# The order of three things around the join of attention and convolution in a one-core decoder step

**Profiler page.** One profiled execution on the slowest core, in us unless ns is written; L12 is line 12 of the kernel. 1 busy time (PEld: TensorE's weight loads), 2 busy tenths in 40 slices (PEclk: granted clock), 3 DMA queues, 4 the chain that ended last, 5 costly groups with the idle time before them and its releaser, 6 DMA issues.

```text
span 815.1 us, 12139 instructions
## 1 busy us (share of the span) xinstructions
PE 707.2 (87%) x5001; PEld 536.0 (66%) x5001; DVE 318.0 (39%) x692; ACT 166.9 (20%) x323; POOL 120.9 (15%) x186
## 2 busy tenths in 40 slices
PE   2599999999999999999998899869999888877810
PEld 1299899889898989999992355555565455544500
DVE  2252323236868852322213655435333212212155
ACT  3152222211253432122200111111111100101011
POOL 2400002110032011000000000123233321212011
PEclk9999999999999999999999999869999989999965
DMA  9744466864245166221139711589999999999853
GB/s 300 309 168 169 156 258 235 308 241 146 78 150 186 54 268 202 90 78 57 48 104 361 314 52 78 187 311 386 411 418 416 412 418 416 417 416 416 344 215 144
DMA packets 39039, 198.41 MB, mean 243 GB/s; under 512 B 7302, under 2 KB 7486, under 8 KB 22968
## 3 DMA queue, kind: packets, MB, share of 16 engines
q1 hardware_dynamic: 30416, 175.52, 55.2%
q0 software_dynamic: 8352, 21.81, 7.6%
q10 hardware_dynamic: 216, 0.30, 0.2%
HBM read 188.47 MB, written 17.40 MB: 253 GB/s over the span
## 4 chain that ended last, share of the span: by engine, by line
PE 80%; DVE 6%; DMA 6%; issue 4%; ACT 2%; SPq 1%; POOL 0%; POOLq 0%; DVEq 0%
PE bank L1543 30%; PE bank L1788 16%; PE bank L1739 7%; PE bank L1807 7%; DMA arena<-in_w_in 5%; PE bank L1687 3%; PE bank L1777 2%; PE bank L1731 2%; PE bank L1684 2%; PE bank L1481 2%; PE bank L1579 2%; PE bank L1642 1%; PE bank L1705 1%; PE bank L1798 1%; ACT arena_b L960 1%
## 5 line engine op out<-in xcount | busy, mean ns | idle before, releaser
L1543 PE MATMUL bank<-h_parts,w_parts 128*128 128x260 f32 x2160 | 273.5, 286 | 1.1 <-DVE w_parts L1018 0.8
L1543 PEld LDWEIGHTS bank<-h_parts,w_parts 128*128 128x128 f32 x2160 | 263.8, 189 | 10.1 <-issue 8.5
L1788 PE MATMUL bank<-arena,arena_b 128*64 128x256 f32 x704 | 86.9, 402 | 14.9 <-issue 13.7
L1018 DVE TENSOR_TENSOR w_parts<-arena,w_parts 128x1024 fp32r<-128x1024 f32 x46 | 56.2, 1222 | 71.2 <-ACT w_parts L863 71.0
L1788 PEld LDWEIGHTS bank<-arena,arena_b 128*64 128x64 f32 x704 | 56.5, 144 | 38.9 <-issue 15.8
L1366 DVE TENSOR_TENSOR arena_b<-bank,arena_b 128x128 f32<-128x128 f32 x32 | 9.3, 292 | 133.8 <-ACT arena_b L966 130.7
L863 ACT ACTIVATE w_parts<-arena 128x1024 fp32r<-128x1024 f32 x46 | 48.4, 1052 | 55.9 <-DMA arena<-in_w_in 41.9
L1739 PE MATMUL bank<-arena,arena_b 128*128 128x512 f32 x128 | 58.6, 612 | 0.0
L805 POOL DMA_INDIRECT y_scratch<-arena_b x32 | 33.4, 1044 | 168.4 <-DVE arena_b L1387 157.2
L1788 PE MATMUL bank<-arena_b 128*64 128x256 f32 x320 | 41.8, 420 | 10.5 <-issue 9.6
L1807 PE MATMUL bank<-arena,arena_b 128*64 128x512 f32 x196 | 47.1, 593 | 0.8 <-DVE arena_b L1372 0.8
(11 more groups left out here) (286 smaller groups left out, 764.9 us busy)
## 6 DMA issues: line engine op xcount, KB each, us to landing
arena<-in_w_gate_up SPq DMA_DIRECT2D x44, 1024.0 KB
arena<-in_w_in SPq DMA_DIRECT2D x46, 512.0 KB, 4.6
arena<-in_w_ada SPq DMA_DIRECT2D x22, 1024.0 KB, 7.1
arena<-in_w_down SPq DMA_DIRECT2D x22, 1024.0 KB
arena_b<-in_w_gate_up SPq DMA_DIRECT2D x20, 1024.0 KB
arena_b<-in_w_down SPq DMA_DIRECT2D x15, 512.0 KB
arena_b<-in_x_prompt SPq DMA_DIRECT2D x8, 512.0 KB, 8.1
arena<-y_scratch SPq DMA_DIRECT2D x4, 1024.0 KB, 9.3
```

Source lines behind the costliest of these rows:

```text
L1018: dve.tensor_tensor(w_parts[:, n % 2, 1], ring[:, n % WRING], w_parts[:, n % 2, 0], ALU.subtract).then_inc(s_wlo, 1)
L1543: ins = pe.matmul(ps[s][:, 0:HALF], w_parts[:, n % 2, wp, k], h_parts[:, hp, k, s * HALF:(s + 1) * HALF], start=(k == 0 and hp == 1), stop ...
L1788: ins = pe.matmul(ps[2 + b][R * hh:R * hh + R, 0:2 * P], hTe[:, b, c * P + jj * R:c * P + jj * R + R], w_gu[slot][jj][:, c, :, hh * P:(hh ...
```

**Timings so far.**

| what | us |
|---|---|
| median of three runs | 815.16 (815.05 to 816.84) |
| the profiled execution's own time | 816.84 |
| its span | 815.1 |
| TensorE busy (matmul) | 707.2 (87%) |
| TensorE busy, 205 to 299 us | 92.09 of 94.00 |
| TensorE busy, 299 to 345 us | 46.00 of 46.00 |
| VectorE busy, 205 to 299 us | 68.85 |
| TensorE idle by name of what it waited for, 200 to 345 us | 1.3 on the fold, 0.6 on the sample scores |

**Task.**

```python
def _front(x, c, g_mix, w_ada, b_ada, w_in):
    ...
    h = _rmsnorm(x, g_mix) * (1 + scale1) + shift1
    q, k, v, b_gate, c_gate, u_in, gate_a, gate_b = jnp.split(h @ w_in, pts, axis=-1)
    ...
def _back(x, mods, o_attn, o_conv, gate_a, gate_b, ...):
    merged = jax.nn.sigmoid(gate_a) * (o_attn @ w_pa) + jax.nn.sigmoid(gate_b) * (o_conv @ w_pb)
    x = x + gate1 * (merged @ w_o)
    h = _rmsnorm(x, g_ffn) * (1 + scale2) + shift2
    return x + gate2 * _hier_moe(h, ...)
```

**Patch.**

`NEARLY` goes from `NCONV` + 3 to `NCONV` + 4, so that the list holds tile 33 (the second gate of block 1) too, and SyncE issues the loads of the two branch projections one tile later. The sample steps `turn_s`, `pv_s` and `join_s` come one iteration earlier in the list. `turn_u` comes after the last halves of the list instead of before them, and TensorE waits ahead of the join for all 17 copies instead of 16.

```diff
-NEARLY = NCONV + 3
+NEARLY = NCONV + 4
...
-            if i in (9, 10, 12, 13, 14):
-                plan.append({9: ("exp_s",), 10: ("norm_s",), 12: ("turn_s",), 13: ("pv_s",), 14: ("join_s",)}[i])
+            if 9 <= i < 14:
+                plan.append((("exp_s",), ("norm_s",), ("turn_s",), ("pv_s",), ("join_s",))[i - 9])
         plan.append(("pv", NS - 1))
+        more_halves(99, NEARLY)
         plan.append(("turn_u", len(batches)))
         batches.append(("u",))
-        more_halves(99, NEARLY)
...
             pe.wait_ge(s_wp, 32)
             pe.wait_ge(s_smo, 1)
-            pe.wait_ge(s_cp, NS)
+            pe.wait_ge(s_cp, len(batches))
             pe.wait_ge(s_o, H)
```

**Outcome.** Run time went up by 1.2%.

| what | before | after |
|---|---|---|
| median, us | 816.0 (815.05 to 817.09, 4 runs) | 825.87 (824.57 to 826.84, 4 runs) |
| ratio to before | | 1.0115, 95% interval 1.0101 to 1.0131 |
| span of the profiled execution, us | 815.1 | 823.4 |
| mean granted TensorE clock over the span | 0.944 | 0.939 |
| instructions | 12139 | 12139 |

The change made the kernel slower by 9.4 us by the ratio (816.0 x 0.0115), with 8.2 to 10.7 us as the interval. Over all runs, without two slow executions of the changed kernel (1057.82 and 2441.68 us), the medians are 816.63 us before (23 runs, 814.5 to 819.5) and 825.26 us after (19 runs, 823.83 to 827.48), which is 8.6 us apart. The forecast was 821.2 us and its range ended at 823.6 us.

A forecast was written before the change was run, and what follows sets the result against it. The prediction took TensorE to bound the kernel from the middle of attention to the join's end. Waits of 3.1 + 0.6 + 2.3 = 6.0 us on 815.2 us gave 821.2 us, range 818.8 to 823.6 us.

The forecast's parts named there:

- That TensorE bounds this part and the change can gain little: Middle of attention to the join's end: TensorE works without a break, no matmul is removed, so hardly any gain.
- A wait of 3.1 us ahead of the transposes of the sample probabilities: turn_s in attention: transposes ready at 275.87 us wait for VectorE's division, ending at 278.93 us; about 3.1 us.
- A wait of 0.6 us for the copy of the convolution state: turn_u, last step before the join: TensorE waits for its copy, which ends at 300.05 us; 0.6 us.
- A wait of 2.3 us for the first merge: Between projections of blocks 0 and 1: TensorE waits for the merge freeing their banks, 2.3 us that tile 33 hid.
- The branch weights could come late, by up to 3 us: Ahead of the join: loads asked for later, at about 307 us; counted as nothing, up to 3 us more possible.
- the missing 3 us: Loss left beyond the three new waits' 6.4 us; the forecast counted nothing for late weights, up to 3 us possible.
- the sum, 3.1 + 0.6 + 2.3 = 6.0 us: The waits at turn_s, turn_u's copy and the first merge, added to 815.2 us to give 821.2 us.
- That nothing later takes up the shift: Output projection, router and expert loads follow the merges, so the 6.0 us should be kept to the end.

**Why the prediction was wrong: the waits came where it put them, and cost more than their length.**

**The main cause of the loss.** The change puts TensorE's steps ahead of the results that they need, at three places where it had no break before (3.2, 0.9 and 2.3 us of waiting), and in the profiled execution the two longer waits are followed by matmuls at half clock. From the middle of attention to block 2 of the join the kernel took 69.17 us before and 79.33 us after. With transposes that nobody reads, 24 in the first long wait and 18 in the second, the waits were filled, the matmuls behind them ran at full clock, that stretch took 76.16 us, and the kernel took 1.0076 of the time before (1.0053 to 1.0098), not 1.0115 (1.0101 to 1.0131). So in these traces 3.2 us of the stretch's 10.2 us are the lowered clock, and 7.0 us are waiting and starting again. Over all runs, where the medians with and without the filling are 1.7 us apart and the single runs overlap, the share of the clock is less certain.

**That TensorE bounds this part and the change can gain little: right.** It was busy for all of 299 to 345 us before.

**A wait of 3.1 us ahead of the transposes of the sample probabilities: right.** TensorE waited 3.2 us for the division on VectorE. With the sample steps put back in their old places the wait was gone and the kernel took 1.0047 of before. The forecast stopped at the wait, though: the three transposes and 24 matmuls of the next half took 0.83 + 3.96 = 4.79 us after it, against 0.48 + 2.89 = 3.37 us before.

**A wait of 0.6 us for the copy of the convolution state: right in kind, short in size.** The copy's row is 0.59 us, TensorE stood for 0.9 us, as 0.25 us more passed between the end of the copy and the first matmul, and its first four matmuls then took 1.11 us, not 0.88. In the trace of a kernel with this part of the change alone the stretch grew by 1.14 us. Its whole time did not: 0.9987 of before, with 0.9971 to 1.0003 as interval.

**A wait of 2.3 us for the first merge: right.** It measured 2.3 us. With tile 33 (the second gate of block 1) back between the two projections, and the branch weights asked for earlier again, it was gone and the kernel took 1.0067 of before. Here too the matmuls behind it were left out of the forecast: 1.57 + 3.02 = 4.59 us after the wait, 0.88 + 1.75 = 2.63 us where there is none.

**The branch weights could come late, by up to 3 us: this did not happen.** The larger load landed in 11.7 us, where it had taken 17.1. It was issued at 308.67 us and so landed only about 0.6 us or less before the copy of the convolution state ended (320.98 us). The profile puts the 1.14 us that TensorE's weight loader stood ahead of the join down to this load, but with turn_u alone moved, the load issued at 292.7 us and landed by some 310 us, it stood for the same 1.14 us. So the missing 3 us, which the forecast had put there as a risk, came from somewhere else.

**The step that failed** is the sum, 3.1 + 0.6 + 2.3 = 6.0 us, in which a wait of TensorE costs its own length and nothing more. The trace of before held the missing term: ahead of the output projection TensorE waits 2.3 us for the last merge, and the first 16 matmuls behind it took 8.73 us, the next like them 7.06. Windows of 1 us in the kernel before show the end of that wait and what follows it (columns: stretch, its length, busy time and count of TensorE matmul, TensorE weight load, VectorE, ScalarE, GpSimd, then granted TensorE clock, DMA share, GB/s):

```profile
429.00:430.00 1.00, 0.03 (x1) 0.03 (x2) 0.97 (x3) 0.00 (x0) 0.00 (x0) 1.00 1.09 209
430.00:431.00 1.00, 1.00 (x2) 0.21 (x3) 0.96 (x2) 0.00 (x0) 0.00 (x0) 0.64 0.79 299
431.00:432.00 1.00, 1.00 (x2) 0.14 (x1) 0.97 (x2) 0.00 (x0) 0.00 (x0) 0.50 0.99 397
...
433.00:434.00 1.00, 1.00 (x3) 0.23 (x2) 0.97 (x2) 0.00 (x0) 0.00 (x0) 0.66 1.02 418
434.00:435.00 1.00, 1.00 (x3) 0.18 (x2) 0.20 (x1) 0.00 (x0) 0.00 (x0) 1.00 0.84 332
```

Had the forecast added 1.7 us (8.73 - 7.06) behind each of the two long waits, it would have read 6.0 + 3.4 = 9.4 us, or 824.6 us, with a measured loss of 9.4 us by the ratio (8.2 to 10.7). That the two agree to the tenth is luck: behind the first long wait the loss was 1.4 us and behind the second 2.0 us, and over all runs the kernel lost 8.6 us. The Trainium skill, "TensorE: Matmul & The Clock Gate", section "Part 1: The HAM clock gate", has the same mechanism: a monitor watches how busy TensorE has been and lets its clock run at 2.4 or at 1.2 GHz. The granted clock of 1.00 and 0.50 in these windows agrees with it.

**That nothing later takes up the shift: right.** In the profiled executions the first expert transpose starts 547.43 - 538.47 = 9.0 us later than before, and the span ends 8.3 us later. The two profiled executions also differ by about 1 us ahead of the stretch, for a reason given in the last section.

**What to carry to other kernels.**

Where an engine is busy without a break, a new order of the same work can be priced from the trace before: for each moved step, compare the moment at which its input is done with the moment at which the engine would now arrive. To each such wait of TensorE add what the same trace shows behind a wait of that length, found by comparing the first group behind it with a like group later on; here it was 1.7 us behind 2.3 us. It is a likely price and not a sure one, as the next section shows. And when a step is moved out from between two others, ask what its time was covering.

**What the runs showed of the hardware that was not expected.**

The same wait does not lower the clock in every execution. A wait of 1.3 us for VectorE in attention, which no kernel here touches, was followed by 24 matmuls of 4.59 to 4.61 us in five of the six traces, that of the kernel before among them, and of 3.06 us in that of the changed kernel. Chain of waits, before:

```profile
216.66 1.37 PE bank L1596 x12
218.03 4.60 PE bank L1543 x24
```

and after:

```profile
217.09 1.37 PE bank L1596 x12
218.45 3.06 PE bank L1543 x24
```

The wait of about 2.3 us for the first merge was followed by a slow stretch in the changed kernel (3.02 us for 8 matmuls) and by none with the sample steps put back (1.75 us). The like wait ahead of the output projection had a slow one in five of six traces (8.64 to 8.73 us) and none in one (7.03 us). Behind the 3.2 us wait (empty of work) both traces that have it are slow; behind the 0.9 us wait none of five is. This is worth 1.5 to 1.7 us each time. It may be part of the spread of one kernel's own runs, 814.5 to 819.5 us for the kernel before; no run here shows that. The same section of the Trainium skill says that the number of slow matmuls at a kernel's start varies from run to run, since the monitor's window runs free of the kernel; in this case's traces the same wait in the middle of a kernel went both ways. What decides it in a given execution was not tried.
